# A two-layer hybrid transformer: order of the search passes in a recurrence, of chunk decays, and of the second layer's latent steps

## The chip, the cores and the metric

The kernel is one program on one core of one Trainium2 chip. A core has a matrix engine (TensorE, PE in the rows; PEld is its weight load), VectorE (DVE), ScalarE (ACT), GpSimd (POOL) and SyncE (SP), which issues most transfers. Each engine works through its own queue in order and waits on semaphores that the others raise. The metric is the device time of one execution in microseconds (us); a median of several runs is compared.

## The reference

Two transformer layers over 1024 tokens of width 1024, in fp32. What matters here:

```python
# layer 1: attention over 256 selected tokens, and a recurrence over all of them
score = jnp.einsum('bth,bths->bts', wi, jax.nn.relu(jnp.einsum('bthd,bsd->bths', qi, ik)))
_, sel = lax.top_k(score, topk)
...
w_log = -jax.nn.softplus(-(w0 + jnp.tanh(wd) @ w_decay_up)) - 0.5
decay = jnp.exp(-jnp.exp(w_log.astype(jnp.float32)))
kk = kk / jnp.maximum(jnp.linalg.norm(kk, axis=-1, keepdims=True), 1e-12)
...
S = S * w_t[:, :, None, :] + sa[..., None] * b_t[:, :, None, :] + v_t[..., None] * k_t[:, :, None, :]
...
f = (jax.nn.silu(hf @ w_ffn_gate) * (hf @ w_ffn_up)) @ w_ffn_down
x = x + g_f * rms_norm(f, ffn_post_norm)
# layer 2: latents, normed and turned by positions before they are multiplied up
u = _rmsnorm(h, g_mix_pre[i])
z = u @ w_in[i]
q = (_rmsnorm(q_lat, g_q_lat[i]) @ w_q_up[i]).reshape(bsz, s, N_HEADS, QK_DIM)
kv = (_rmsnorm(kv_lat, g_kv_lat[i]) @ w_kv_up[i]).reshape(bsz, s, N_HEADS, NOPE_DIM + V_DIM)
q_pe = _rope(q_pe, positions)
k_pe = _rope(k_rope[:, :, None, :], positions)
```

## The kernel before

The tokens are cut into eight tiles of 128 (`t` is 0 to 7). The program for each engine is written out by hand in the order in which that engine is to work; a `Signal` counts what an engine has done, and `at(event)` is the count another engine waits for. `Banks` says which event frees a PSUM bank. The change touches two places.

**The recurrence of layer 1 (439 to 883 us).** A tile goes through 33 steps, and a new tile starts every seventh round (`rounds_of`, L1076), so in a round up to five tiles stand at steps 7 apart. Steps 0 to 6 are `front` (decays, keys, transposes), 7 to 20 `free` (inverting triangular blocks by doublings), 21 to 32 `state` (the state itself and the output). In each round an engine handles the oldest tile first. All small front matrices share PSUM bank 7: two low-rank products `low` (steps 0, 1; DVE adds a row to them: `sig`, `aa`), `cum` (step 2; ACT makes `Pm` and `Pi`, DVE `Pe`), `tot` (step 3; ACT makes the chunk decay `PC`, L1542), four transposes (steps 5 and 6), and two products of the state steps, `out gate` (step 30) and the transposed output `yT` (step 32, L1350), which waits until bank 7 is free. In step 2 DVE makes `mx` (L1482, raw rows plus GpSimd's `mixed`) and then `Pe` (L1484, which waits for ACT's `Pi`). In step 3 DVE makes `kk` (L1489), ACT squares it into `tmp` (L1540), DVE sums the squares (L1491), GpSimd takes the power `norm` (L1570), and in step 4 DVE goes on with the norm (L1499), `kk` and `arow`, `rrow`, `krow` and `bonus` (L1503 to L1512). Products of 64x64 blocks then give `MK` (L1251).

The selection of 256 tokens is a search for a threshold by bits. It is a generator, `best_rows`, of 223 passes: first counting passes, one for each of six tiles and each candidate (tiles 5 to 7: DVE compares, L802, and ACT sums, L820, from a generator `best_sums` of its own; tiles 2 to 4: DVE counts alone, L806), then for each tile four passes that make the mask: signs, count and ties (L873, L875, L876), a scan (L879), a limit (L882), the mask (L885). 172 passes have run when the recurrence starts, so 27 counting passes and the 24 of the masks are left. `rwkv_vector` and `rwkv_scalar` put three passes ahead of each round's work, which ends them in round 16. Attention needs the masks much later.

**End of layer 1 and the latents of layer 2 (2025 to 2166 us).** `post_*` norms the feed-forward's output rows of a tile, adds the residual, norms again, and TensorE transposes the tile (`post_turn`, L2182); `post_out_vector` and `post_out_scalar` (L2196, L2210) copy four of eight blocks each to `hT2`. Tiles 0 to 3 have been summed earlier: their transposes are copied first, and then `tail_vector` and `tail_scalar` take tiles 4 to 7. `lat2_tensor` transposes tiles 0 to 3, makes `q` blocks 0 to 3 (L2448), transposes tiles 4 to 7, makes `q` blocks 4 to 7, transposes the positions into bank 0, makes `k` blocks 0 to 7, transposes the normed `q` latents (L2477), and goes on with the product `q2` (L2654). A `q` block whose `t` is a multiple of four waits for the copies of its whole group of four. On DVE `lat2_vector` runs the norm of `q` (L2500 to L2506, 3072 columns), then copies the positions out of bank 0 (L2538), the `k` rows, the angles, the norms of `k` in two halves, and then the `qlT` copies of the even tiles (L2567), for which `q2` waits.

Of the kernel before, what the change touches and what calls it, by code (L numbers as in the profile page):

```python
# [1073 lines left out]


def rounds_of():  # L1076

    for g in range(STEP * (NT - 1) + LAST):
        yield g, [(t, g - STEP * t) for t in range(NT) if 0 <= g - STEP * t < LAST]
# [386 lines left out]
def front_vector(v, K, t, j):  # L1466
# [3 lines left out]
    if j in (0, 1):  # L1470
# [8 lines left out]
        v.tensor_tensor((sig, aa)[j], bank(K, 7), rowB[:, (W0_ROW, A0_ROW)[j], :], ADD).then_inc(*V.up(("low", t, j)))  # L1479
    if j == 2:  # L1480
        v.wait_ge(*G.at(("mixed", t)))
        v.tensor_tensor(mx, mx, K.prev[:, 0:1024], ADD).then_inc(*V.up(("mx", t)))  # L1482
        v.wait_ge(*S.at(("Pi", t)))
        v.scalar_tensor_tensor(Pe, sig, 0.5 * E05, bank(K, 7), MUL, ADD).then_inc(*V.up(("Pe", t)))  # L1484
    if j == 3:
# [29 lines left out]
def front_scalar(s, K, t, j):  # L1515
# [18 lines left out]
    if j == 3:  # L1534
        s.wait_ge(*V.at(("Pe", t)))
        s.activation(K.Pes[t % 3], K.Pes[t % 3], ACT.Exp, bias=K.mask("shift")[:, 2:3]).then_inc(*S.up(("Pe", t)))
        if t:
            s.wait_ge(*V.at(("bonus", t - 1)))
        s.wait_ge(*V.at(("kk", t)))
        s.activation(K.tmp, K.kk, ACT.Square).then_inc(*S.up(("kk", t)))  # L1540
        s.wait_ge(*T.at(("tot", t)))
        s.activation(K.PCs[:, t % 4, :], p[:, 0:8], ACT.Exp, bias=K.mask("shift")[:, 3:4]).then_inc(*S.up(("PC", t)))  # L1542
    if j in (5, 6):
# [50 lines left out]
def rwkv_tensor(pe, K):  # L1594
    rwkv_start(pe, K)
    pe.wait_ge(*K.D["mk"].at("mk"))
    for _, tiles in rounds_of():
        for t, r in tiles:
            if r >= STATE:
                state_tensor(pe, K, t, r - STATE)  # L1600
            elif r >= FREE:
                free_tensor(pe, K, t, r - FREE)
            else:
                front_tensor(pe, K, t, r)


def rwkv_vector(v, K):
    rwkv_start(v, K)
    v.memset(K.H, 0.0).then_inc(*K.V.up(("H", 0, 0)))
    for g, tiles in rounds_of():  # L1610
        if g < BEST_ROUNDS:
            for _ in range(3):
                next(K.best, None)
        if g == BEST_ROUNDS:
            for _ in K.best:
                pass
        for t, r in tiles:
            if r >= STATE:
                state_vector(v, K, t, r - STATE)
            elif r >= FREE:  # L1620
                free_vector(v, K, t, r - FREE)
            else:
                front_vector(v, K, t, r)


def rwkv_scalar(s, K):
    rwkv_start(s, K)
    s.wait_ge(*K.D["mk"].at("mk"))
    for g, tiles in rounds_of():
        if g < BEST_ROUNDS:  # L1630
            for _ in range(3):
                next(K.sums, None)
        if g == BEST_ROUNDS:
            for _ in K.sums:
                pass
        for t, r in tiles:
# [4 lines left out]
            else:  # L1641
                front_scalar(s, K, t, r)


# [601 lines left out]

def tail_vector(v, K, P):

    for n in range(4, NT + 3):
        if n < NT:  # L2250
            post_mean(v, K, P, n)
        if 5 <= n <= NT:
            post_sum(v, K, P, n - 1)
# [5 lines left out]

def tail_scalar(s, K, P):  # L2260
    for n in range(4, NT + 4):
        if n < NT:
            post_square(s, K, P, n)
        if 5 <= n <= NT:
            post_square2(s, K, P, n - 1)
# [171 lines left out]
def lat2_block(pe, K, key, t):  # L2437
# [3 lines left out]
    w = K.wlat[0 if key == "q" else 1]  # L2441
    if t % 4 == 0:
        pe.wait_ge(*D["w0" if key == "q" else "w1"].at(("lat2", key)))
        for E in (V, S):
            pe.wait_ge(*E.at(("hT", "p2", t + 3)))
    pe.wait_ge(*B.free(t))
# [81 lines left out]
def lat2_vector(v, K):  # L2528
# [5 lines left out]
    for h in range(2):  # L2534
        v.wait_ge(*S.at(("lat2", "q", 4 * h + 3)))
    lat2_norm(v, K, ("q",), slice(0, 8), 0, 384, "q normed")
    v.wait_ge(*T.at("pos"))
    v.tensor_copy(K.pos, bank(K, 0)[:, 0:8]).then_inc(*V.up("pos"))  # L2538
    lat2_rows_vector(v, K, "k", HALVES[0])
    v.wait_ge(*V.own())  # L2540
# [20 lines left out]
    lat2_rows_vector(v, K, "k", HALVES[1])  # L2561
    v.wait_ge(*S.at(("lat2", "k", 7)))
    lat2_norm(v, K, ("k", 1), HALVES[1], 384, 256, ("k normed", 1))
    for t in range(0, NT, 2):
        v.wait_ge(*T.at(("qlT", t)))
        for j in range(3):
            v.tensor_scalar(K.qlT[:, j, t * 128:(t + 1) * 128], bank(K, t)[:, j * 128:(j + 1) * 128], col(K, "q_lat", j), None,  # L2567
                            MUL).then_inc(*V.up(("qlT", t)))
    cos3, sin3 = [K.trig[:, i, :].rearrange("p (t j) -> p t j", t=8) for i in range(2)]
    ra, rb = K.sq2[:, :, 0:16], K.sq2[:, :, 16:32]  # L2570
# [546 lines left out]
def vector_program(v, K):  # L3117
# [10 lines left out]
    rows_vector(v, K, "down", (NM,), P2_ROWS[0])  # L3128
    for t in range(4):
        post_out_vector(v, K, K.posts["p2"], t)  # L3130
    tail_vector(v, K, K.posts["p2"])
    K.V.mark(("end", "p2"))
# [15 lines left out]
def scalar_program(s, K):  # L3148
# [9 lines left out]
    rows_scalar(s, K, "down", (NM,), P2_ROWS[1])  # L3158
    for t in range(4):
        post_out_scalar(s, K, K.posts["p2"], t)  # L3160
    tail_scalar(s, K, K.posts["p2"])
    K.S.mark(("end", "p2"))
# [156 lines left out]
```

## Time and profile before

| | us |
|---|---|
| median of 3 runs | 3829.42 (3828.99 to 3829.85) |
| the profiled execution, own time | 3827.32 |
| its span | 3826.0 |
| PE busy | 3473.7 (91%) |
| DVE busy | 1779.5 (47%) |
| ACT busy | 917.6 (24%) |
| POOL busy | 345.7 (9%) |

The chain that ended last lies on PE for 75% of the span, on DVE for 8% and on ACT for 3%. In a profile row the time is the start from the span's beginning, then the duration, the engine, the line in the kernel, the output and the inputs, and in square brackets how long the engine sat idle before it and what ended that. A fp32 matmul stands as two records or more, so xN on PE is twice the program's count or more. PEclk is the granted clock as a share of 2.4 GHz. In tenths, the PE row of the page is 6 to 7 at its start, falls to 4 to 7 around the recurrence's first fifth, and is 9 almost everywhere after the middle.

### The profile page before, as it was taken

The page shows a single profiled execution, that of the slowest core. Times are in us where ns is not written, and L with a number is a line of the kernel's source. Part 1 is how long each engine was busy: PE and PEld are TensorE (multiplying, and loading weights), DVE is VectorE, ACT ScalarE, POOL GpSimd, SP SyncE. Part 2 cuts the span into 40 slices and gives each one's busy share as a digit, 9 for nine tenths or more (in the row PEclk, how much of TensorE's full clock was granted, in tenths as well). Part 3 has the DMA queues.
Part 4 walks back from the last instruction along what each step waited for, and adds up shares of the span by engine and source line. Part 5 has one row for each costly group of instructions (what it writes and reads, how often), then busy time and mean ns, then how long its engine had stood idle before and what let it go on. Part 6 is the DMA issues. An engine that isn't in the chain of part 4 may idle for free.

```text
span 3826.0 us, 51800 instructions
## 1 busy us (share of the span) xinstructions
PE 3473.7 (91%) x21830; PEld 2725.6 (71%) x21846; DVE 1779.5 (47%) x2886; ACT 917.6 (24%) x1666; POOL 345.7 (9%) x277
## 2 busy tenths in 40 slices
PE   6989658887889899999997898999999999999998
PEld 3757447674667688888885676886667788887877
DVE  2258886653335622223453444532226544444556
ACT  2146523332332500000122233100004211111112
POOL 0000156661000000000000000000000000000000
PEclk8999778998999999999999999999999999999999
DMA  6156301110011311112231100111124111113434
GB/s 202 43 67 209 127 18 52 36 41 12 17 56 61 116 55 48 47 50 83 94 132 57 34 1 23 50 28 50 37 90 132 55 50 45 50 45 115 143 105 149
DMA packets 216071, 270.22 MB, mean 71 GB/s; under 512 B 11068, under 2 KB 176226, under 8 KB 215587
## 3 DMA queue, kind: packets, MB, share of 16 engines
q1 hardware_dynamic: 210555, 247.87, 20.3%
q10 hardware_dynamic: 3192, 11.17, 1.6%
q0 software_dynamic: 2096, 7.87, 0.5%
q8 instruction: 175, 2.87, 0.3%
q14 instruction: 53, 0.43, 0.0%
HBM read 232.80 MB, written 34.08 MB: 70 GB/s over the span
## 4 chain that ended last, share of the span: by engine, by line
PE 75%; DVE 8%; ACT 3%; issue 2%; POOL 0%; DMA 0%; DVEq 0%; ACTq 0%; POOLq 0%
PE psum L1934 17%; PE psum L1936 17%; PE psum L1938 17%; PE psum L2951 3%; PE psum L1174 3%; PE psum L1706 2%; PE psum L1729 2%; PE psum L2800 2%; PE psum L2448 2%; PE psum L2654 2%; PE psum L2822 2%; PE psum L2811 1%; PE psum L1717 1%; PE psum L1192 1%; PE psum L1760 0%
## 5 line engine op out<-in xcount | busy, mean ns | idle before, releaser
L1934 PE MATMUL psum<-hT_hi,wcut_lo 128*128 128x512 f32 x1856 | 588.9, 394 | 16.8 <-DVE hT_lo L1973 16.8
L1938 PE MATMUL psum<-hT_lo,wcut_hi 128*128 128x512 f32 x1856 | 582.0, 390 | 0.0
L1936 PE MATMUL psum<-hT_hi,wcut_hi 128*128 128x512 f32 x1856 | 581.9, 390 | 0.0
L1934 PEld LDWEIGHTS psum<-hT_hi,wcut_lo 128*128 128x128 f32 x1856 | 350.0, 189 | 96.7 <-DVE hT_lo L1973 17.9
L1938 PEld LDWEIGHTS psum<-hT_lo,wcut_hi 128*128 128x128 f32 x1856 | 349.8, 188 | 73.4
L1936 PEld LDWEIGHTS psum<-hT_hi,wcut_hi 128*128 128x128 f32 x1856 | 350.1, 189 | 72.7
L1916 DVE CAST wcut_hi<-raw 128x1024 fp32r<-128x1024 f32 x256 | 176.9, 691 | 475.0 <-PE psum L1938 450.5
L1934 PE MATMUL psum<-wcut_hi,xcut_lo 128*128 128x512 f32 x1120 | 348.1, 392 | 19.0 <-DVE xcut_lo L2052 13.8
L1936 PE MATMUL psum<-wcut_hi,xcut_hi 128*128 128x512 f32 x1120 | 346.7, 391 | 0.0
L1938 PE MATMUL psum<-wcut_lo,xcut_hi 128*128 128x512 f32 x1120 | 346.5, 391 | 0.0
L1033 POOL TENSOR_TENSOR st<-st,nhalf 128x1 f32<-128x1 f32 (+2 forms) x78 | 62.0, 802 | 3046.3 <-DVE st L674 3046.3
L1918 DVE TENSOR_TENSOR wcut_lo<-raw,wcut_hi 128x1024 fp32r<-128x1024 f32 x256 | 313.8, 1226 | 8.8
L1934 PEld LDWEIGHTS psum<-wcut_hi,xcut_lo 128*128 128x128 f32 x1120 | 211.3, 189 | 64.9 <-DVE xcut_lo L2052 15.7
L1936 PEld LDWEIGHTS psum<-wcut_hi,xcut_hi 128*128 128x128 f32 x1120 | 211.6, 189 | 44.4
L1938 PEld LDWEIGHTS psum<-wcut_lo,xcut_hi 128*128 128x128 f32 x1120 | 211.3, 189 | 44.1
L506 PE MATMUL psum<-slot,hT 128*128 128x256 f32 (+1 forms) x1024 | 223.4, 378 | 4.3 <-DMA slot<-in_w_in 4.3
L506 PEld LDWEIGHTS psum<-slot,hT 128*128 128x128 f32 x1024 | 192.9, 192 | 33.8 <-issue 5.9
L2023 ACT ACTIVATE xcut_hi<-fS 128x512 fp32r<-128x512 f32 x88 | 55.0, 632 | 329.8 <-PE psum L1938 325.8
L2354 ACT ACTIVATE fS<-psum 128x1024 f32<-128x1024 f32 x22 | 22.7, 1030 | 427.6 <-PE psum L1938 427.6
L2345 DVE TENSOR_TENSOR fS<-fS,psum 128x1024 f32<-128x1024 f32 x22 | 26.9, 1221 | 190.9 <-PE psum L1938 190.9
L820 ACT ACTIVATE counted<-counted 128x1024 bf16<-128x1024 bf16 (+2 forms) x99 | 92.9, 941 | 48.2 <-DVE counted L802 48.2
L2800 PEld LDWEIGHTS psum<-Vv,pTb 128*128 128x128 f32 x576 | 73.9, 198 | 29.7 <-DVE pTb L2841 10.2
(434 smaller groups left out, 4629.8 us busy)
## 6 DMA issues: line engine op xcount, KB each, us to landing
raw<-in_w_ffn_down SPq DMA_DIRECT2D x88, 512.0 KB, 3.5
raw<-in_w_ffn_up SPq DMA_DIRECT2D x66, 512.0 KB, 3.8
slot<-in_ada_w SPq DMA_DIRECT2D x24, 1024.0 KB, 11.4
raw<-in_w_in SPq DMA_DIRECT2D x28, 512.0 KB, 5.4
raw<-in_w_ffn_gate SPq DMA_DIRECT2D x22, 512.0 KB, 3.8
slot<-in_w_in SPq DMA_DIRECT2D x8, 1024.0 KB, 6.0
raw<-in_w_out SPq DMA_DIRECT2D x16, 512.0 KB, 3.5
x_one<-xrow SPq DMA_DIRECT2D x16, 512.0 KB, 2.7
```

Source lines behind the costliest of these rows:

```text
L506: mm = pe.matmul(p[:, 0:n], K.hT[:, k, t * 128:(t + 1) * 128], w[:, k, 0:n], start=k == 0, stop=k == 7, skip_group_check=True)
L820: s.activation(a, a, ACT.Copy, accum_out=K.top[:, 0, t - 2:t - 1]).then_inc(*K.S.up(("counted", n, t)))
L1174: mm = pe.matmul(b0[par][half(c), cols64(q, o)], lhs(c, q, par), rhs(c, q, par), start=start, stop=stop, skip_group_check=True)
L1706: mm = pe.matmul(bank(K, 6)[:, 0:128], K.ckv2[:, b, :], K.pT[i][:, b, :], start=b == 0, stop=b == t, skip_group_check=True)
L1729: mm = pe.matmul(p[:, o:o + n], K.qa[h % 2][:, t * 128:(t + 1) * 128], K.ckvT2[:, o:o + n], start=True, stop=t < 2, skip_group_check=True)
L1916: v.tensor_copy(hi, raw).then_inc(*K.V.up())
L1918: v.tensor_tensor(lo, raw, hi.bitcast(F), SUB).then_inc(*K.V.up(("cut", name, n)))
L1934: pe.matmul(outs[i], al, bs[i][0], start=start, stop=False, skip_group_check=True)
L1936: pe.matmul(outs[i], ah, bs[i][0], start=False, stop=False, skip_group_check=True)
L1938: mm = pe.matmul(outs[i], ah, bs[i][1], start=False, stop=stop, skip_group_check=True)
L2800: mm = pe.matmul(p[:, h * 64:(h + 1) * 64], K.pT2[i][:, b, :], K.Vv[:, b, h * 64:(h + 1) * 64], start=b == 0, stop=b == t, skip_group_chec ...
L2951: mm = pe.matmul(bank(K, b, 2)[:, h], K.wo[q % 2][j][:, k, :], xT[:, k, h], start=k == 0, stop=k == 3, skip_group_check=True)
```

## The change

1. Recurrence: the 51 passes come behind each round's work, no longer ahead of it, two a round up to round 20 and one a round from 21 to 29, on DVE and on ACT alike.
2. `rwkv_tensor` no longer has TensorE wait for the end of the stage before (`rwkv_start`); the single events remain.
3. Step 2 on DVE: `Pe` ahead of `mx`. Step 3 on ACT: `PC` ahead of the square `tmp`.
4. Tail: the copies of tiles 0 to 3 stand between the norm steps of tiles 4 to 7. Every latent block waits for the copies of its own tile alone.
5. Latents on DVE: the positions' copy ahead of the norm of `q`, and the `qlT` copies ahead of the norm of `k`'s second half.

```diff
+def best_steps(g):
+    return 2 if g < 21 else 1
...
     if j == 2:
+        v.wait_ge(*S.at(("Pi", t)))
+        v.scalar_tensor_tensor(Pe, sig, 0.5 * E05, bank(K, 7), MUL, ADD).then_inc(*V.up(("Pe", t)))
         v.wait_ge(*G.at(("mixed", t)))
         v.tensor_tensor(mx, mx, K.prev[:, 0:1024], ADD).then_inc(*V.up(("mx", t)))
-        v.wait_ge(*S.at(("Pi", t)))
-        v.scalar_tensor_tensor(Pe, sig, 0.5 * E05, bank(K, 7), MUL, ADD).then_inc(*V.up(("Pe", t)))
...
         s.activation(K.Pes[t % 3], K.Pes[t % 3], ACT.Exp, bias=K.mask("shift")[:, 2:3]).then_inc(*S.up(("Pe", t)))
+        s.wait_ge(*T.at(("tot", t)))
+        s.activation(K.PCs[:, t % 4, :], p[:, 0:8], ACT.Exp, bias=K.mask("shift")[:, 3:4]).then_inc(*S.up(("PC", t)))
         if t:
             s.wait_ge(*V.at(("bonus", t - 1)))
         s.wait_ge(*V.at(("kk", t)))
         s.activation(K.tmp, K.kk, ACT.Square).then_inc(*S.up(("kk", t)))
-        s.wait_ge(*T.at(("tot", t)))
-        s.activation(K.PCs[:, t % 4, :], p[:, 0:8], ACT.Exp, bias=K.mask("shift")[:, 3:4]).then_inc(*S.up(("PC", t)))
...
 def rwkv_tensor(pe, K):
-    rwkv_start(pe, K)
...
     for g, tiles in rounds_of():
-        if g < BEST_ROUNDS:
-            for _ in range(3):
-                next(K.best, None)
...
+        if g < BEST_ROUNDS:
+            for _ in range(best_steps(g)):
+                next(K.best, None)
...
-def tail_vector(v, K, P):
+def tail_vector(v, K, P, outs=False):
     for n in range(4, NT + 3):
         if n < NT:
             post_mean(v, K, P, n)
+            if outs:
+                post_out_vector(v, K, P, n - 4)
...
-    if t % 4 == 0:
+    if t == 0:
         pe.wait_ge(*D["w0" if key == "q" else "w1"].at(("lat2", key)))
-        for E in (V, S):
-            pe.wait_ge(*E.at(("hT", "p2", t + 3)))
+    for E in (V, S):
+        pe.wait_ge(*E.at(("hT", "p2", t)))
...
-    lat2_norm(v, K, ("q",), slice(0, 8), 0, 384, "q normed")
     v.wait_ge(*T.at("pos"))
     v.tensor_copy(K.pos, bank(K, 0)[:, 0:8]).then_inc(*V.up("pos"))
+    lat2_norm(v, K, ("q",), slice(0, 8), 0, 384, "q normed")
...
     lat2_rows_vector(v, K, "k", HALVES[1])
-    v.wait_ge(*S.at(("lat2", "k", 7)))
-    lat2_norm(v, K, ("k", 1), HALVES[1], 384, 256, ("k normed", 1))
     for t in range(0, NT, 2):
         v.wait_ge(*T.at(("qlT", t)))
...
+    v.wait_ge(*S.at(("lat2", "k", 7)))
+    lat2_norm(v, K, ("k", 1), HALVES[1], 384, 256, ("k normed", 1))
```

ACT's copies and sums (`tail_scalar`, `best_sums`) move in the same way as DVE's. Line numbers in the order rows below are those of each kernel; after the change the same statements stand 4 to 8 lines further down.

DVE's queue in rounds 16 to 18, where the masks' passes (L873 to L885) stand among the front steps (`kk`, `sm`, `Pe`) and the doublings (`TX`); a minus is the kernel before, a plus the changed one:

```order
+L1265 TENSOR_TENSOR TX<-psum,mk 128x512
+L1487 SCALAR_TENSOR_TENSOR Pe<-sig,psum 128x512
+L1489 TENSOR_TENSOR mx<-mx,prev 128x1024
 L879 SCALAR_TENSOR_TENSOR rank<-tied,top 128x512
-L1260 TENSOR_TENSOR TX<-psum,mk 128x512
-L1489 TENSOR_TENSOR kk<-mx,rowB 128x512
-L1491 TENSOR_REDUCE sm<-tmp 128x8
-L1494 SCALAR_TENSOR_TENSOR tmp<-aa,rowB 128x512
-L1496 SCALAR_TENSOR_TENSOR krow<-tmp,mx 128x512
 L882 SCALAR_TENSOR_TENSOR tied<-rank,tied 128x512
+L1265 TENSOR_TENSOR TX<-psum,mk 128x512
+L1494 TENSOR_TENSOR kk<-mx,rowB 128x512
```

The passes of the 512-column tile stood in rounds 10 and 11 and stand in 16 and 17, behind the round's own work, and `Pe` stands ahead of `mx`.

ACT's queue at step 3 of a front tile, before:

```order
L1536 ACTIVATE Pe<-Pe,mk 128x512
L1540 ACTIVATE tmp<-kk 128x512
L1542 ACTIVATE PC<-psum,mk 128x8
L1276 ACTIVATE XX<-psum 128x1024
L1400 ACTIVATE Y<-psum 128x2x4x64
```

and after:

```order
L1541 ACTIVATE Pe<-Pe,mk 128x512
L1543 ACTIVATE PC<-psum,mk 128x8
L1547 ACTIVATE tmp<-kk 128x512
L1281 ACTIVATE XX<-psum 128x1024
L1405 ACTIVATE Y<-psum 128x2x4x64
```

`PC`, which frees bank 7, no longer stands behind the square of `kk`.

DVE's queue in the latents, before:

```order
L2514 COPY lat<-psum 128x384 x2
L2500 TENSOR_TENSOR sqb<-lat 128x3072
L2502 TENSOR_REDUCE st<-sqb 128x8
L674 TENSOR_SCALAR st<-st 128x8
L2506 TENSOR_TENSOR lat<-lat,st 128x8x384
L2538 COPY pos<-psum 128x8
L2514 COPY lat<-psum 128x288 x2
```

and after:

```order
L2522 COPY lat<-psum 128x384 x2
L2545 COPY pos<-psum 128x8
L2508 TENSOR_TENSOR sqb<-lat 128x3072
L2510 TENSOR_REDUCE st<-sqb 128x8
L674 TENSOR_SCALAR st<-st 128x8
L2514 TENSOR_TENSOR lat<-lat,st 128x8x384
L2522 COPY lat<-psum 128x288 x2
```

The positions' copy, which frees bank 0 for the first `k` block, has moved ahead of the norm of `q`.

## Rows read from the trace of the kernel before

**Rows 1.** Windows of the recurrence: us, busy PE PEld DVE ACT POOL, clock, DMA.

```profile
439.40:483.10 43.70, 15.09 (x95) 8.74 (x95) 33.96 (x65) 18.31 (x36) 17.05 (x10) 0.50 0.18 66
483.10:537.00 53.90, 27.71 (x448) 21.54 (x448) 50.40 (x64) 9.97 (x16) 24.31 (x16) 0.66 0.09 30
537.00:585.60 48.60, 33.62 (x781) 30.26 (x782) 36.52 (x34) 13.75 (x21) 32.18 (x17) 0.83 0.11 35
585.60:627.30 41.70, 36.70 (x927) 32.32 (x928) 28.86 (x34) 14.76 (x23) 30.93 (x20) 0.88 0.12 41
```

**Rows 2.** Groups of DVE instructions, 490 to 556 us: count, busy us, mean ns, idle.

```profile
L879 DVE TENSOR_TENSOR_SCAN rank<-tied,top 128x384 f32<-128x384 bf16 (+5 forms) x6 | 11.2, 1870 | 0.2
...
L876 DVE TENSOR_SCALAR tied<-scores,top 128x384 bf16<-128x384 f32 (+5 forms) x6 | 5.1, 850 | 0.0
...
L1482 DVE TENSOR_TENSOR mx<-mx,prev 128x1024 f32<-128x1024 f32 x1 | 1.2, 1216 | 0.0
```

**Rows 3.** Timeline of DVE in rounds 8 to 16.

```profile
489.25 0.69 DVE L1479 TENSOR_TENSOR aa<-psum,rowB 128x512 f32<-128x512 f32 x1 [0.31 <-PE psum L1440]
...
505.48 0.68 DVE L1489 TENSOR_TENSOR kk<-mx,rowB 128x512 f32<-128x512 f32 x1
...
514.39 0.17 DVE L1499 TENSOR_SCALAR sm<-sm 128x8 f32<-128x8 f32 x1
...
548.73 2.59 DVE L879 TENSOR_TENSOR_SCAN rank<-tied,top 128x1024 f32<-128x1024 bf16 x1
...
553.50 2.17 DVE L885 SCALAR_TENSOR_TENSOR maskb<-over,tied 128x1024 bf16<-128x1024 bf16 x1
```

**Rows 4.** Timeline of ACT in rounds 2 and 3.

```profile
454.90 1.06 ACT L820 ACTIVATE counted<-counted 128x1024 bf16<-128x1024 bf16 x1 [3.75 <-DVE counted L802]
...
457.72 0.71 ACT L1536 ACTIVATE Pe<-Pe,mk 128x512 f32<-128x512 f32 x1
```

**Rows 5.** Timeline of DVE in round 23.

```profile
598.19 0.69 DVE L1484 SCALAR_TENSOR_TENSOR Pe<-sig,psum 128x512 f32<-128x512 f32 x1 [0.34 <-ACT Pi L1533]
```

**Rows 6.** Timeline of all engines, rounds 37 to 39, with a later front tile.

```profile
686.73 1.99 DVE L1482 TENSOR_TENSOR mx<-mx,prev 128x1024 f32<-128x1024 f32 x1
...
692.53 1.67 DVE L1391 TENSOR_TENSOR Y<-Y,ysq 128x512 f32<-128x512 f32 x1 [1.52 <-ACT XX L1276]
...
697.43 0.25 ACT L1542 ACTIVATE PC<-psum,mk 128x8 f32<-128x8 f32 x1
...
697.83 1.09 PE L1350 MATMUL psum<-ident,Y 128*128 128x128 f32 x4 [4.45 <-ACT PC L1542]
...
698.32 2.14 POOL L1570 TENSOR_TENSOR sm<-sm,cst 128x8 f32<-128x8 f32 x1 [3.00 <-DVE sm L1491]
...
704.08 0.69 DVE L1260 TENSOR_TENSOR TX<-psum,mk 128x512 f32<-128x512 f32 x1 [4.39 <-PE psum L1174]
```

**Rows 7.** What TensorE waited for ahead of L1350: us, times.

```profile
  ACT PC L1542: 17.8, 4
```

**Rows 8.** Timeline of the latents.

```profile
2034.53 22.57 PE L2448 MATMUL psum<-wlat,hTb 128*128 128x384 f32 x64 [1.91 <-ACT hTb L2210]
...
2070.42 20.88 PE L2448 MATMUL psum<-wlat,hTb 128*128 128x384 f32 x64 [1.43 <-ACT hTb L2210]
...
2104.20 34.12 PE L2448 MATMUL psum<-wlat,hTb 128*128 128x288 f32 x128 [12.75 <-DVE pos L2538]
...
2143.75 3.19 DVE L2567 TENSOR_SCALAR qlT<-psum,cols 128x128 f32<-128x128 f32 x12
...
2147.04 17.64 PE L2654 MATMUL psum<-slot,qlT 128*128 128x384 f32 x48 [6.09 <-DVE qlT L2567]
```

**Rows 9.** Windows of the latents, columns as in group 1.

```profile
2104.20:2108.00 3.80, 3.79 (x8) 2.80 (x9) 0.00 (x0) 0.00 (x0) 0.00 (x0) 0.50 0.00 0
2108.00:2112.00 4.00, 4.00 (x14) 2.93 (x14) 0.46 (x1) 0.00 (x0) 0.00 (x0) 0.76 0.01 4
2147.00:2151.00 4.00, 3.96 (x7) 2.22 (x8) 1.57 (x6) 0.00 (x0) 0.00 (x0) 0.51 0.64 219
```

More of the change, by code:

```diff
@@ L1610, in rwkv_vector @@
     for g, tiles in rounds_of():
-        if g < BEST_ROUNDS:
-            for _ in range(3):
-                next(K.best, None)
-        if g == BEST_ROUNDS:
-            for _ in K.best:
-                pass
         for t, r in tiles:
@@ L1623, in rwkv_vector @@
                 front_vector(v, K, t, r)
+        if g < BEST_ROUNDS:
+            for _ in range(best_steps(g)):
+                next(K.best, None)
+        if g == BEST_ROUNDS:
+            for _ in K.best:
+                pass
 def rwkv_scalar(s, K):
@@ L1629, in rwkv_scalar @@
     for g, tiles in rounds_of():
[L1630 to L1635, printed above, removed]
         for t, r in tiles:
@@ L1642, in rwkv_scalar @@
                 front_scalar(s, K, t, r)
+        if g < BEST_ROUNDS:
+            for _ in range(best_steps(g)):
+                next(K.sums, None)
+        if g == BEST_ROUNDS:
+            for _ in K.sums:
+                pass
 def rwkv_pool(g, K):
@@ L2257, in tail_vector, with tail_scalar @@
             post_out_vector(v, K, P, n - 3)
-def tail_scalar(s, K, P):
+def tail_scalar(s, K, P, outs=False):
     for n in range(4, NT + 4):
@@ L2263, in tail_scalar @@
             post_square(s, K, P, n)
+            if outs:
+                post_out_scalar(s, K, P, n - 4)
         if 5 <= n <= NT:
@@ L3128, in vector_program @@
     rows_vector(v, K, "down", (NM,), P2_ROWS[0])
-    for t in range(4):
-        post_out_vector(v, K, K.posts["p2"], t)
-    tail_vector(v, K, K.posts["p2"])
+    tail_vector(v, K, K.posts["p2"], True)
     K.V.mark(("end", "p2"))
@@ L3158, in scalar_program @@
     rows_scalar(s, K, "down", (NM,), P2_ROWS[1])
-    for t in range(4):
-        post_out_scalar(s, K, K.posts["p2"], t)
-    tail_scalar(s, K, K.posts["p2"])
+    tail_scalar(s, K, K.posts["p2"], True)
     K.S.mark(("end", "p2"))
```

## The prediction

> **What bounds the kernel now.** I read the page first (what ended last), then the windows of the two places that the change touches, then the timelines inside them; everything else in the kernel keeps its order, so it should keep its time. The recurrence is cut into pieces of seven rounds, one new tile each. The second piece takes 53.9 us, of which DVE is busy 50.40, and the third 48.6; the fourth takes only 41.7 although it carries more matmuls than either [rows 1]. What the first three have and the fourth lacks is the search. So DVE bounds rounds 7 to 16 and the dependences between engines bound the later ones. The mask passes are six groups of instructions, 5.1 to 11.2 us each and 43.6 us together [rows 2], all between 490 and 556 us. In the latents nothing is busy for long: TensorE waits 12.75 us for a copy of eight columns that stands behind a norm in DVE's queue, and 6.09 us for the `qlT` copies that stand behind another [rows 8].
>
> **Rounds 0 to 6.** TensorE is at half clock and nearly idle, DVE is busy 33.96 of 43.7 us [rows 1]. Ahead of `Pe`'s exponent ACT waits 3.75 us for a comparison and then sums for 2.8 us (454.90 to 457.72) [rows 4]; the same sums stand once more ahead of the first transposes' copy. Now two sums follow `mx` and two follow `bonus`, each with a wait for DVE's comparison, so part of this stays. The counts ahead of the first step 4 (about 2 us) fall to two of three. I take -6. The bounds are 0 and -10, the time in which DVE is idle.
>
> **Rounds 7 to 13.** This piece loses about 30 us of DVE work: the 43.6 of the masks less eight instructions that ran after 537 us, at 1.2 to 2.6 us each [rows 2, 3]. It gains counting passes, about 9. DVE then has some 29 us and is no bound; the piece's own dependences are, and they can take no more than the 41.7 us of the fourth piece, which has a state tile on top; I take 35. What is exposed of the new passes: 16.2 us now lie between `aa` and `kk` and 8.9 between `kk` and the norm [rows 3], and one pair of passes stands in each gap, the pair in round 11 with ACT's sums ahead of the copies of transposes. That is about 5 us. Sum 40 against 53.9: -14. The bounds are -19 (nothing exposed) and -5.
>
> **Rounds 14 to 20.** The old mask work here was 43.6 - 30 = 14 us, some 11 of it on the path. Now 14 passes of 384 to 768 columns stand here, some 19 us. Those of rounds 15, 19 and 20 fall into waits of DVE; those of 14, 16, 17 and 18 do not in full, about 8. -3, bounds -11 and +5.
>
> **Rounds 21 to 29.** Here are the nine widest passes, with a scan of 2.59 us and a mask of 2.17 us [rows 3], and one of three instructions: about 20 us where none were. DVE is idle for 12.8 us of this piece [rows 1], and half of it is in the right rounds (22, 27, 29). 9 us exposed. And `mx` moves behind `Pe`: `Pe` waits for `Pi` anyway [rows 5], `mx` used that wait, and behind it costs 1.99 us [rows 6] ahead of `kk`. +11, bounds +2 and +22.
>
> **The chunk decay.** With a fifth tile under way, `yT` (L1350) waits 4.45 us for bank 7, that is for `PC`, which stands behind the square of `kk` [rows 6]. It happens four times, 17.8 us [rows 7]. With `PC` first, the bank is free before `Y` is ready (692.53 + 1.67 = 694.2), and L1350 starts at about 694.3 instead of 697.83. `mx` behind `Pe` now fills DVE's wait of 1.52 us ahead of `Y` and hangs over by 0.5. So TensorE gains about 3.1, and `TX` comes at 701 instead of 704.08. What is late next is GpSimd's power: it ends at 698.32 + 2.14 = 700.5, plus the same 0.5. Both meet within a us, so 3.3 each and -13. Bounds 0 and -15.
>
> The recurrence: -6 - 14 - 3 + 11 - 13 = -25. TensorE's missing fence at the start is inside the -6, since the first sum waits for DVE no earlier than before.
>
> **Tail and `q` blocks.** TensorE waits 1.91 us for the copies of four tiles, and 1.43 us in the second group [rows 8]. Both waits go, as a block needs its own tile's copies alone, and a `q` block of over 5 us (22.57 / 4) gives the next tile's copies time. ACT and DVE now do the norms of tiles 4 to 7 between the copies; the third and fourth block must not be kept waiting, and by my count copy 3 is ready just when it is needed. -4, bounds 0 and -5.3.
>
> **Positions ahead of the norm.** The wait of 12.75 us becomes the copy of the last `q` row and of the positions, about 1.1: -11.7. The norm then runs beside the `k` blocks. These ran at clock 0.50 for 3.8 us and at 0.76 for 4 [rows 9] after the wait; without it 3.8 x 0.5 + 4 x 0.24 = 2.9 us go too. **`qlT` ahead of the second norm.** DVE's twelve copies take 3.19 us and ACT's the same beside them, so the wait of 6.09 us [rows 8] shrinks to about 1.3: -4.8. The norm moved behind them is needed only after `q2`, 17.64 us [rows 8]. The four us at 0.51 that follow [rows 9] should partly go: -1, bounds 0 and -2. The latents: -4 - 11.7 - 2.9 - 4.8 - 1 = -24.4.
>
> **Sum.** -25 - 24.4 = -49.4: own time 3827.3 - 49.4 = 3777.9. The median of the runs was 2.1 above the profiled execution, so 3780.
>
> **Rivals.** (a) *The spread passes hide nothing.* Each lengthens its round by its own duration, since rounds are chains and the passes stand at every round's end on both engines. For: DVE's idle time is small pieces. Against: the wait ahead of `TX` alone is 4.39 us [rows 6]. It would cost 8 + 9 more in rounds 14 to 29 and 5 in 7 to 13: +22, 3802. (b) *The decay frees nothing*, because `Y`, the state or GpSimd is as late as `PC`: +13, 3793. Against it speaks `Y`'s end at 694.2. (c) *GpSimd's neighbourhood.* `mx` takes 1.2 us in one place [rows 2] and 1.99 in another where GpSimd works beside it [rows 6]; the fourth piece has 30.93 us of GpSimd work where the second had 24.31 [rows 1]. If each of nine passes and each `mx` there is stretched by 0.8 to 1 us, +9, 3789. The Trainium skill (SBUF — State Buffer, Who interferes with whom) says that a DVE instruction with two SBUF inputs and a GpSimd instruction that reads SBUF shut each other out for a whole instruction; the two rows on `mx` agree with it. (d) *The passes hide in full*, in rounds 14 to 29: -12, 3768. (e) *Slower:* the passes tear holes into TensorE's work. Its clock falls to half after waits (0.50 after the 12.75 us) [rows 8, 9], and in rounds 7 to 27 it stood at 0.66, 0.83 and 0.88 [rows 1]. At 0.50 throughout, its busy time there would grow by 27.71 x 0.32 + 33.62 x 0.66 + 36.70 x 0.76 = 59 us. All of it on the path would beat the gain of 49: 3839. It decides only if five sixths of the 59 are exposed, and the passes that leave rounds 7 to 13 speak against it, as TensorE waits less there.
>
> That the change doesn't do what it says is not left open for the two long waits: the queues in the order rows show both.
>
> **How the numbers follow.** Forecast 0.60; (a) 0.12; (b) 0.08; (c) 0.08; (d) 0.08; (e) 0.04. The forecast's own spread is about 13 us to either side, from the bounds of rounds 0 to 29. The range 3764 to 3802 holds the forecast, (b), (c), (d) and the near half of (a), and leaves out some 2 in 10. A measurement of this kernel can tell about 0.2% (8 us) from no change. Faster by more: 0.95; within: 0.01; slower: 0.04.
>
> **What would show it.** In the changed kernel's trace: the second piece (from `MK` of one tile to the next) at about 40 us, the fourth at 50 or more; TensorE's wait for `PC` ahead of L1350 gone and the pieces from 627 us on 3 us shorter each, four of them, with GpSimd's power the last ahead of step 4; the first `k` block some 1 us behind the last `q` block and at full clock; `q2` about 4 us behind the last `k` block. It would be wrong if the fourth piece grew by over 20 us, if the clock in rounds 7 to 27 fell, or if a stretch outside the two places changed.

## The result, and the profile after

The changed kernel takes 3810.74 us (median of 5 runs, 3807.57 to 3813.72), the kernel before 3829.42: ratio 0.9952, 95% interval 0.9937 to 0.9966. That is 18.7 us faster where 49 were forecast, and outside the range of 3764 to 3802. The profiled execution took 3813.68 (span 3812.4), 13.6 less than that of before.

Windows of the recurrence, cut at `MK` as in [rows 1], columns as there:

```profile
439.40:481.40 42.00, 13.04 (x93) 8.23 (x93) 28.27 (x45) 12.50 (x24) 16.39 (x10) 0.50 0.18 70
481.40:531.30 49.90, 26.92 (x447) 21.82 (x448) 38.49 (x55) 15.97 (x28) 24.35 (x16) 0.65 0.09 33
531.30:580.10 48.80, 35.45 (x783) 31.07 (x783) 43.56 (x46) 13.96 (x21) 28.46 (x17) 0.79 0.10 35
580.10:630.50 50.40, 38.92 (x927) 34.17 (x928) 43.42 (x47) 14.77 (x23) 34.66 (x20) 0.83 0.10 34
```

The second piece fell by 4 us, not 14, the third stayed, the fourth grew by 8.7. DVE is busy for only 38.49 of the second piece's 49.90 us, and yet it is long. Of what TensorE waited for from 627 to 900 us (total, times, longest) these are the first two lines and the one for `PC`, which was 17.8 us in [rows 7]:

```profile
PE psum L1466 <- DVE Pe L1511: 11.1, 4, 3.0
PE psum L1355 <- DVE Y L1396: 9.7, 3, 7.8
...
PE psum L1355 <- ACT PC L1543: 0.9, 2, 0.4
```

PE and DVE in the latents, answering to [rows 8]:

```profile
2035.95 20.84 PE L2456 MATMUL psum<-wlat,hTb 128*128 128x384 f32 x64
...
2068.46 21.11 PE L2456 MATMUL psum<-wlat,hTb 128*128 128x384 f32 x64
...
2090.50 31.28 PE L2456 MATMUL psum<-wlat,hTb 128*128 128x288 f32 x128 [0.77 <-DVE pos L2545]
...
2125.93 15.72 PE L2662 MATMUL psum<-slot,qlT 128*128 128x384 f32 x48 [1.53 <-ACT qlT L2602]
```

Two of the four waits are gone and two have shrunk, to 0.77 and 1.53. At the end of the 48 matmuls of `q2` in the last row (2141.65 against 2164.68) the changed kernel is 23.0 us ahead, although it came into the tail 3.5 us late: the latents gave 26.5. But at the end of the span it is only 13.6 ahead. The loss of 9.4 lies in layer 2, behind those matmuls, in code that was not touched.

Each experiment is told below by two figures. The first is the median against that of before in the same session (3827.0 to 3829.7). The second is called "last `MK`": the start of the last tile's `MK`, counted from DVE's first instruction of the recurrence, less the same in the kernel before (378.6 us); in the changed kernel it is +1.4. Single executions of one kernel differ by some 10 us end to end (once, with the decay alone, by 34 us at a mean clock of 0.90 for 0.95), so for the recurrence the second figure is the sharper one. But it comes from one profiled execution of each kernel, and it has a spread of its own. The three kernels below whose recurrence is that of before (the latents, the positions' copy and the `qlT` copies) have +0.3, -0.2 and -2.2, and two that share another recurrence have -5.8 and -9.0. Differences under some 3 us are therefore not told apart by it.

### The profile page after: what moved, and what is told of

It is laid out like the page before. It is cut to its first block, busy times and chain, and to the rows that moved or that the text cites. A ratio compares the mean times of both kernels' runs of the same rounds, so it can differ in the third digit from the quotient of the medians.

```text
span 3812.4 us, 51806 instructions
## 1 busy us (share of the span) xinstructions
PE 3484.8 (91%) x21830; PEld 2735.9 (72%) x21846; DVE 1791.5 (47%) x2886; ACT 918.1 (24%) x1666; POOL 344.0 (9%) x277
## 4 chain that ended last, share of the span: by engine, by line
PE 75%; DVE 8%; ACT 3%; issue 2%; POOL 0%; DMA 0%; DVEq 0%; ACTq 0%
PE psum L1938 18%; PE psum L1940 17%; PE psum L1942 17%; PE psum L2959 3%; PE psum L1179 2%; PE psum L1710 2%; PE psum L2456 2%; PE psum L1733 2%; PE psum L2808 2%; PE psum L2830 2%; PE psum L2662 2%; PE psum L2819 1%; PE psum L1721 1%; PE psum L1197 1%; PE psum L2675 0%
## 5 line engine op out<-in xcount | busy, mean ns | idle before, releaser
L1938 PEld LDWEIGHTS psum<-hT_hi,wcut_lo 128*128 128x128 f32 x1856 | 350.6, 189 | 96.9 <-DVE hT_lo L1977 17.9
L1942 PEld LDWEIGHTS psum<-hT_lo,wcut_hi 128*128 128x128 f32 x1856 | 350.4, 189 | 73.6
L2353 DVE TENSOR_TENSOR fS<-fS,psum 128x1024 f32<-128x1024 f32 x22 | 26.9, 1221 | 190.9 <-PE psum L1942 190.9
```

The lines of the kernel that those rows point to most:

```text
L1938: pe.matmul(outs[i], al, bs[i][0], start=start, stop=False, skip_group_check=True)
L1942: mm = pe.matmul(outs[i], ah, bs[i][1], start=False, stop=stop, skip_group_check=True)
```

## The experiments: which part of the change did what

**The latents and the tail alone** (parts 4 and 5 of the change on the kernel before).

> The kernel before with the tail's and the latents' part of the change alone (parts 4 and 5), the recurrence untouched. All theories expect that the product q2 starts 20 to 22 us earlier than before, as the changed kernel's trace shows these steps at work. Theory A (the gain of the latents is given back later to TensorE's half-clock stretches, whose places vary): the total is only 12 to 18 us below before. Rival B (the latents' gain lasts, and the recurrence's part of the change makes the kernel slower and takes it back): 22 to 26 us below before.

3809.45 against 3827.34, ratio 0.9949 (0.9933 to 0.9965): -18 us. `q2` starts 25.2 us earlier. The latents are the whole gain of the changed kernel. The profiled execution is 27.1 us ahead at the end of the same 48 matmuls and 17.9 at the end of the span, so they lose 9 us by themselves: theory A.

**The recurrence alone** (parts 1, 2 and 3).

> The kernel before with the recurrence's part of the change alone (parts 1, 2 and 3). The prediction gave these parts -25 us. Theory A (the passes that are spread cost as much as the chunk decay gives): +1 to +5 us against before, attention starting some 4 us later. Rival (the loss of the changed kernel lies elsewhere, and this part works as predicted): -20 to -25 us.

3830.29, ratio 1.0008 (0.9999 to 1.0017); last `MK` +0.4: theory A. Where the prediction had -25, nothing was gained.

**The positions' copy alone, and the `qlT` copies alone.**

```diff
-    lat2_norm(v, K, ("q",), slice(0, 8), 0, 384, "q normed")
     v.wait_ge(*T.at("pos"))
     v.tensor_copy(K.pos, bank(K, 0)[:, 0:8]).then_inc(*V.up("pos"))
+    lat2_norm(v, K, ("q",), slice(0, 8), 0, 384, "q normed")
```

> The kernel before with the positions' copy ahead of the norm of q as the only edit. The prediction gave it -11.7 for the wait and -2.9 for the cold clock, -14.6 us. Both theories expect the first k block 11 to 13 us earlier and q2 13 to 16 earlier. Theory A (half-clock stretches behind it fall otherwise and give part back): 5 to 12 us below before at the end. Rival (what is won here lasts): 13 to 16 below.

> The kernel before with the qlT copies ahead of the norm of k's second half as the only edit. The prediction gave it -4.8 and -1 for the clock. Theory A: q2 starts 4.5 to 5 us earlier, and the end is anywhere from 0 to 8 us below before, as TensorE's half-clock stretches fall. Rival (what is won lasts): 5 to 6 below before, with no half-clock stretch changed.

Positions: 14.8 us less between tail and `q2` (forecast 14.6), at the end a ratio of 0.9982 (0.9972 to 0.9992), some 6 us. `qlT`: `q2` starts 4.6 us earlier after the tail, at the end 0.9999 (0.9989 to 1.0008), nothing that can be measured. One place where the gain goes is seen ahead of layer 2's output product. The kernel before:

```profile
2421.31 2.00 PE L2800 MATMUL psum<-Vv,pTb 128*128 128x64 f32 x16 [1.16 <-DVE pTb L2841]
2423.15 1.04 PE L2811 MATMUL psum<-ident,Lgb 128*128 128x128 f32 x8
2425.05 2.00 PE L2800 MATMUL psum<-Vv,pTb 128*128 128x64 f32 x16 [0.85 <-DVE pTb L2841]
2426.85 0.70 PE L1934 MATMUL psum<-hT_hi,wcut_lo 128*128 128x512 f32 x2
```

and the changed kernel, the same work:

```profile
2401.49 2.00 PE L2808 MATMUL psum<-Vv,pTb 128*128 128x64 f32 x16 [1.16 <-DVE pTb L2849]
2403.32 1.68 PE L2819 MATMUL psum<-ident,Lgb 128*128 128x128 f32 x8
2405.86 3.67 PE L2808 MATMUL psum<-Vv,pTb 128*128 128x64 f32 x16 [0.85 <-DVE pTb L2849]
2409.29 1.20 PE L1938 MATMUL psum<-hT_hi,wcut_lo 128*128 128x512 f32 x2
```

The waits are the same to a hundredth; the matmuls behind them take 3.67 for 2.00. The clock there, before and then after:

```profile
2424.00:2428.00 4.00, 3.15 (x23) 2.79 (x22) 3.70 (x4) 1.37 (x2) 0.00 (x0) 1.00 0.00 0
```

```profile
2405.00:2409.00 4.00, 3.15 (x16) 3.15 (x15) 3.89 (x4) 0.00 (x0) 0.00 (x0) 0.50 0.00 0
2409.00:2413.00 4.00, 4.00 (x12) 3.23 (x12) 3.06 (x6) 2.95 (x3) 0.00 (x0) 0.50 0.53 157
```

That is 1.2 GHz for 2.4. This one place takes back 4.3 to 4.4 us in the profiles of all eight kernels that have the positions' copy moved, the one with it alone among them, and nothing in the other twelve, the kernel with `qlT` alone among them. Summed over layer 2 up to the down product (2140 to 2860 us) the clock took 14.0 us of TensorE's busy time before (busy times one minus clock, in windows of 4 us) and 21.6 after, a difference of 7.6 us beside the 9.4 lost. From 2347 to 2424 us of the kernel before, the two traces stay 19.9 to 19.2 us apart, so TensorE did the same work at the same pace ahead of this place; what decides is not shown by these traces.

## The experiments: the passes

**Spread as in the change, alone; three a round but behind it; spread but ahead of the round.** The edits are `best_steps` and the place of its loop.

> The kernel before with the search's passes spread (part 1) as the only edit: two a round to round 20 and one to round 29, behind each round's work. The prediction gave it -6 - 14 - 3 + 9 = -14 us. Theory A (passes beside GpSimd's work are stretched, DVE's busy time between 439 and 640 us grows by some 10 us, and hardly any of it is hidden): +6 to +12 us. Rival (the swap of Pe and mx, and not the passes, makes the later pieces long): -8 to -14 us.

> The kernel before with its passes still three a round, but behind the round's work and no longer ahead of it. Theory A (what costs is that passes come beside GpSimd's work of the front steps and that there are more rounds with passes): within 3 us of before, the fourth piece 41.7. Rival (the place behind the round, not the spreading, costs): as much above before as the spread kernel, +3 to +6 us.

> The kernel before with two passes a round to round 20 and one to round 29, but ahead of the round's work as before. Theory A (spreading costs by itself, wherever in the round): +3 to +8 us, fourth piece 50 us. Rival (only the place behind the round costs): -8 to 0 us, as the second piece falls and the fourth stays near 44.

**No pass ahead of round 30** (the loop takes none there, and all 51 ahead of round 30).

> The kernel before with no search pass in rounds 0 to 29 and all 51 in one block ahead of round 30, so that the first four pieces show what the recurrence takes without them. The prediction used 35 us for the second piece's own dependences (bound 41.7). Theory A (the spread passes were nearly hidden and the forecast went wrong on the piece itself): second piece 41 to 46 us. Rival (the forecast of 35 was right and the changed kernel's 49.9 is 15 us of exposed passes): 34 to 37 us. Both: third and fourth piece 40 to 43, the total 20 to 45 us above before, because the block lies on the path.

| passes | pieces 2, 3, 4, 5, us | exposed in 1 to 5 | DVE's time on them | last `MK` | ratio |
|---|---|---|---|---|---|
| none before round 30 | 38.7, 38.1, 40.2, - | 0 | 62.7 | +14.8 | |
| before: three, ahead | 53.9, 48.6, 41.7, 47.4 | 38.5 | 73.6 | 0 | |
| three, behind | 54.5, 53.9, 41.7, 47.4 | 45.4 | 82.6 | +6.9 | 1.0017 (1.0008 to 1.0026) |
| 2 and 1, ahead | 42.5, 48.2, 51.3, 51.7 | 36.6 | 76.2 | -1.9 | 0.9995 (0.9985 to 1.0004) |
| 2 and 1, behind | 47.4, 50.4, 49.5, 51.5 | 43.4 | 82.1 | +4.7 | 1.0006 (0.9996 to 1.0017) |

"Exposed" is each piece less that of the first row (the first piece, some 32 us without passes, by the start of its `MK`; the fifth against 47.4). "DVE's time on them" is the sum of the durations of the passes' 105 records on DVE. Three things follow. The second piece without passes takes 38.7, outside both ranges of the expectation (41 to 46, and 34 to 37), so both parts of the forecast's 40 were too low. Spreading by itself gains nothing that these figures can tell: 36.6 us exposed for 38.5. And behind the round costs 7 us against ahead of it, whichever way the passes are spread. Behind round g is the same place in the queue as ahead of round g+1: the change delays every pass by one round, and which operations of the other engines it meets changes. The same 105 records take 6 to 9 us longer there. The spread alone cost a little less than its theory A had said (medians +4.6 us). Three a round behind went with its rival and beyond it (+7.5). The spread ahead went with its rival in total (-1.5), but its fourth piece is 51 us, as its theory A had it. The kernel with all passes in a lump came out at 3839.69 (one run), 12 us above before and not 20 to 45: the lump lengthens its piece by 53 us where the old place exposed 38.5.

DVE's passes in the kernel spread behind the round:

```profile
485.73 2.26 DVE L859 SCALAR_TENSOR_TENSOR top<-top 128x6 f32<-128x6 f32 x1
488.03 2.91 DVE L802 TENSOR_SCALAR counted<-scores,top 128x1024 bf16<-128x1024 f32 x1
490.86 1.21 DVE L1260 TENSOR_TENSOR RR<-psum,mk 128x1024 f32<-128x1024 f32 x1
...
506.88 0.17 DVE L859 SCALAR_TENSOR_TENSOR top<-top 128x6 f32<-128x6 f32 x1
507.08 1.64 DVE L802 TENSOR_SCALAR counted<-scores,top 128x1024 bf16<-128x1024 f32 x1
```

and GpSimd in that kernel at the first three:

```profile
485.63 2.34 POOL L1564 TENSOR_TENSOR prev<-prev,mx 128x1024 f32<-128x1024 f32 x1
488.05 2.34 POOL L1566 TENSOR_TENSOR prev<-prev,muB 128x1024 f32<-128x1024 f32 x1
490.35 1.72 POOL L1568 TENSOR_TENSOR prev<-prev,vrow 128x512 f32<-128x512 f32 x1
```

In that kernel's trace the operation on six columns takes 2.26 us and ends when GpSimd's first operation does (487.97). The comparison starts with the second (488.05 to 490.39) and ends 0.55 us behind it, 2.91 us for the 0.75 that it takes alone. Which of the two starts first matters: at 506.88 the six columns start 0.03 us ahead of a GpSimd operation (506.91 to 508.18) and take 0.17, and the comparison behind them, which starts during it, takes 1.64. The prediction's sentence from the Trainium skill (SBUF — State Buffer, Who interferes with whom) spoke of two-input instructions; the same section names `tensor_scalar` among those that can take the shared pair, and the rows on L802 agree.

**The same two schedules with GpSimd's mixing cut to 8 columns.**

> The kernel before with GpSimd's five mixing operations of steps 0 and 1 cut from 1024 or 512 columns to 8 (the mixing with the previous token is left out for the other columns). With it GpSimd is out of VectorE's way for some 9 us in each piece. Both theories expect a gain, 1 to 4 us in each of the first three pieces. It is the base for the next kernel.

> The kernel with the passes spread behind the round, and GpSimd's five mixing operations of steps 0 and 1 cut to 8 columns in the same way (the same part is left out). With full GpSimd work the spreading moved the last MK from 818.1 to 822.7, +4.5 us. Theory C (rival (c) of the prediction: passes beside GpSimd's work are stretched, and that is the cost of spreading them behind the round): with the small GpSimd work the spread kernel is even with or ahead of its base, -10 to 0 us by the last MK. Rival (the passes lie on the path by their own durations): +3 to +6 as with full work.

Last `MK` -23.8 and -26.2 (pieces 49.8, 45.6, 41.6, 45.6 and 43.0, 42.6, 46.7, 48.9). With GpSimd's work there, spreading behind the round costs 4.7; without it, it gains 2.3. DVE's time on the passes is 63.2 and 66.8 us here, for 73.6 and 82.1. Theory C and rival (c) are borne out: a difference of 7 us, more than the spread of the figure, goes with GpSimd's work. The edit also shortens what DVE waits for from GpSimd (`mixed`), and the two are not told apart. The 37 to 45 us that stay exposed in the table are passes that lie on the path. (End to end, one run each, the two took 3795.95 and 3806.05. Between 790 and 1400 us TensorE loses 8 to 9 us more to the half clock in the second than in the first; why is not shown.)

## The experiments: the decay, the swap and a better kernel

**`PC` ahead of the square, alone.**

> The kernel before with the chunk decay ahead of the square on ScalarE as the only edit. The prediction gave it -13 us (-15 to 0). Theory A (TensorE's wait ahead of the transposed output moves on to Y and GpSimd's power is late next, so that a tile gains 1.5 to 2.5 us): -6 to -10 us, with the wait of 17.8 us for the decay gone. Rival (b) of the prediction (it frees nothing): -1 to +1. If the loss in the changed kernel comes only from the passes, -13 in full is the third possibility.

3822.23 against 3827.34, ratio 0.9992 (0.9975 to 1.0009), which end to end is not told from no change; last `MK` -5.8. The kernel below that adds the latents has the same code for the recurrence, and there it is -9.0, with 45.4, 45.7, 45.4 and 45.4 us in the four late pieces for 47.2, 45.5, 47.2 and 45.4. The prediction had 13. The first late piece of the two kernels, with the columns of [rows 1]:

```profile
627.98:675.15 47.17, 39.44 (x935) 33.24 (x936) 31.05 (x36) 16.06 (x25) 33.69 (x22) 0.89 0.11 36
```

```profile
627.65:673.01 45.36, 36.95 (x935) 31.02 (x936) 31.01 (x36) 15.86 (x25) 33.66 (x22) 0.96 0.11 37
```

The work is the same, and the piece takes 1.8 us more at a mean clock of 0.89 than at 0.96. The place in the kernel with the latents from which 3.3 us a tile were to come:

```profile
743.70 0.68 DVE L1260 TENSOR_TENSOR TX<-psum,mk 128x512 f32<-128x512 f32 x1
744.58 1.23 DVE L1499 TENSOR_SCALAR sm<-sm 128x8 f32<-128x8 f32 x1 [0.20 <-POOL sm L1570]
745.85 0.20 DVE L1501 RECIPROCAL sm<-sm 128x8 f32<-128x8 f32 x1
746.09 1.59 DVE L1503 TENSOR_TENSOR kk<-kk,sm 128x512 f32<-128x512 f32 x1
747.78 1.78 DVE L1506 SCALAR_TENSOR_TENSOR Pe<-kk,Pe 128x512 f32<-128x512 f32 x1
```

`TX` comes 4 us earlier in its piece and the norm is the last to arrive, both as forecast. But at the moment GpSimd has the norm ready it starts its product for the bonus, and DVE's eight columns take 1.23 us for 0.17 and `kk` 1.59 for 0.69. In the late pieces of the kernel before, where `TX` came 3 to 4 us behind the norm, they took 0.17 and 0.69. The two tiles of the kernel before in which the norm was the last to arrive (at 566.8 and 606.0) show the longer times too; the second is:

```profile
605.98 1.23 DVE L1499 TENSOR_SCALAR sm<-sm 128x8 f32<-128x8 f32 x1 [0.20 <-POOL sm L1570]
607.24 0.20 DVE L1501 RECIPROCAL sm<-sm 128x8 f32<-128x8 f32 x1
607.48 1.60 DVE L1503 TENSOR_TENSOR kk<-kk,sm 128x512 f32<-128x512 f32 x1
```

Behind the last `MK` the kernel with the decay takes 3.7 us more up to DVE's next norm of `Y` than the kernel before (26.9 for 23.2). Windows of the kernel before there:

```profile
818.00:822.00 4.00, 3.31 (x135) 3.17 (x130) 3.21 (x4) 1.02 (x1) 2.57 (x3) 1.00 0.99 371
822.00:826.00 4.00, 1.91 (x15) 1.01 (x15) 1.23 (x1) 0.00 (x0) 3.92 (x4) 1.00 1.07 293
826.00:830.00 4.00, 4.00 (x115) 3.31 (x115) 1.40 (x3) 0.60 (x1) 0.95 (x2) 1.00 0.15 56
```

of the kernel with the decay:

```profile
813.00:817.00 4.00, 3.31 (x135) 3.17 (x130) 3.21 (x4) 1.02 (x1) 2.56 (x3) 1.00 0.99 371
817.00:821.00 4.00, 1.40 (x14) 0.72 (x13) 0.80 (x1) 0.00 (x0) 3.92 (x4) 0.93 1.07 299
821.00:825.00 4.00, 4.00 (x26) 1.73 (x26) 0.43 (x1) 0.60 (x1) 0.29 (x1) 0.50 0.13 51
```

and of the kernel with only the `qlT` copies moved, whose recurrence is that of before:

```profile
824.70:828.70 4.00, 4.00 (x29) 1.84 (x29) 0.30 (x1) 0.60 (x1) 0.28 (x1) 0.50 0.15 60
```

TensorE waits 2.8 us (3.3 with the decay, 3.2 with the `qlT` copies) for nothing that the profile shows, and stays at full clock in the first and falls to half in the other two. So this loss is not the decay's doing; it falls one way or the other in code that is the same up to there.

**`Pe` ahead of `mx`, alone.**

> The kernel before with Pe ahead of mx on VectorE (part of 3) as the only edit. The prediction gave it +2 us a tile with a front beside state steps. Theory A (mx loses the wait for Pi that hid it and lies ahead of Y, whose end TensorE's L1350 waits for only after PC): the pieces from 627 us are 0 to 1 us longer each, since L1350 waits for PC anyway. Rival (the swap is what makes the changed kernel's last pieces no shorter): 1.5 to 2 us longer each, +6 to +10 us in all by the last MK.

One run, 3831.59; theory A. Pieces from 627 us 47.6, 49.3, 47.0, 47.4: 0.0 to 0.2 longer each. Last `MK` +0.2. Alone it costs nothing that can be seen.

**Latents, tail and decay together, with the old passes.**

> The kernel before with the latents' and the tail's part and the chunk decay ahead of the square, but the old order of passes, of Pe and mx, and the old fence: the parts that helped. Theory A: the parts add, -18 and -4 to -5: -22 to -24 us against before, some 4 us better than the changed kernel. Rival (the phase of TensorE's half-clock stretches decides what a gain ahead of them is worth): anywhere from -12 to -28.

3802.65 against 3827.4, ratio 0.9933 (0.9921 to 0.9946): -24.8, 6 us more than the changed kernel gains, though the two intervals overlap (this one ends at 0.9946, the changed kernel's begins at 0.9937).

**The same with the passes spread ahead of the round; and the changed kernel with the old passes.**

> The latents' and the tail's part, the chunk decay ahead of the square, and two passes a round to round 20 and one to round 29, but ahead of the round; Pe behind mx and the fence as before. Theory A (the parts add; passes ahead of the round are worth -1.5 alone): -24.8 - 1.5 = -26 us against before, within 3 us of the kernel with the old passes. Rival (the spread passes come beside the fifth tile and there take back the decay's gain): -18 to -21, as the changed kernel.

> The changed kernel with only the passes as before (three ahead of each round, rounds 0 to 16), so Pe ahead of mx, the decay ahead of the square, no fence, latents and tail as changed. Theory A (the passes behind the round cost 4 to 6 us, the swap 1 to 3): -21 to -25 us against before, that is 3 to 6 better than the changed kernel. Rival (the swap costs as much as the passes): -17 to -20.

3808.27, ratio 0.9936 (0.9924 to 0.9949), last `MK` -6.6; and 3807.13, ratio 0.9949 (0.9936 to 0.9963), last `MK` -6.7. By the gain in the medians the spread passes cost 3 us in one pair and 1 in the other; the intervals of the ratios overlap, so that is not settled end to end. Whether the swap and the missing fence cost anything once the decay is ahead is not shown either: the fifth piece takes 47.3 us with them and 45.4 without, but the kernel with the decay alone, which has neither, takes 47.2.

**GpSimd's product behind the unit keys.** On the latents, the tail and the decay:

```diff
-        g.wait_ge(*V.at(("kn", t)))
+        g.wait_ge(*V.at(("unit", t)))
         g.tensor_tensor(K.tmp, mx[:, 0:512], K.kn[t % 4], MUL).then_inc(*G.up(("rk", t)))
```

> Latents, tail and the chunk decay as in the best kernel so far, and GpSimd's product for the bonus waits for VectorE's unit keys, so that VectorE's four operations behind the norm do not run beside it. Theory A (what took 1.3 of each tile's 3.3 us of gain is VectorE's small operations at 1.27 us for 0.2 beside GpSimd): the norm's operations at 0.2 us again and each later piece 1 to 2 us shorter than 45.4, total -27 to -31 us against before. Rival (the bonus behind it is then late, or TX or TensorE is next): 45 to 46.5, total -23 to -26.

3791.65 against 3827.04, ratio 0.9909 (0.9896 to 0.9923): -35 us, the best kernel of the study and more than either theory allowed. Last `MK` -19.6. Pieces 2 to 8 are 53.1, 45.7, 38.5, 44.8, 44.0, 44.8 and 43.9. The four late ones are 13.4 us shorter than before in sum, the 13 that the prediction had given to the decay; both theories had left out the third and fourth, which are 6 us shorter. The same operations now:

```profile
734.93 0.68 DVE L1260 TENSOR_TENSOR TX<-psum,mk 128x512 f32<-128x512 f32 x1
735.82 0.17 DVE L1499 TENSOR_SCALAR sm<-sm 128x8 f32<-128x8 f32 x1 [0.21 <-POOL sm L1570]
736.03 0.20 DVE L1501 RECIPROCAL sm<-sm 128x8 f32<-128x8 f32 x1
736.26 0.69 DVE L1503 TENSOR_TENSOR kk<-kk,sm 128x512 f32<-128x512 f32 x1
737.06 1.79 DVE L1506 SCALAR_TENSOR_TENSOR Pe<-kk,Pe 128x512 f32<-128x512 f32 x1
```

From `TX` to `Pe` 2.13 us for 4.08. **The same edit alone, and on the changed kernel:**

> The kernel before with GpSimd's product for the bonus waiting for VectorE's unit keys as the only edit; the chunk decay stays behind the square. Theory A (the last to arrive ahead of step 4 in the later pieces is still the chunk decay's bank, as TX comes 3.5 us after the norm): the pieces from 627 us stay at 47 to 49, only the third and fourth, without that wait, are 2 to 3 us shorter, total -4 to -8 us. Rival (GpSimd's neighbourhood and not the decay sets all pieces): 2 us less in each of the seven, -12 to -15.

> The changed kernel with GpSimd's product for the bonus waiting for VectorE's unit keys as the only further edit. Theory A (the same four operations stood beside GpSimd in the changed kernel's late tiles): 6 to 10 us faster than the changed kernel, -25 to -29 against before. Rival (its spread passes and the swap leave the pieces bounded elsewhere): -17 to -21, as the changed kernel.

Alone: 3824.16, ratio 0.9991 (0.9982 to 1.0000), last `MK` -5.9; pieces 2 to 8 are 53.2, 45.7, 38.5, 47.7, 48.9, 47.2 and 47.5. The third and fourth are 3 us shorter, the later ones not at all, as theory A had it; end to end the 3.4 us are at the edge of what can be told. In the later ones the decay still holds bank 7, as TensorE's waits from 627 to 900 us in that kernel show, the same as in [rows 7]:

```profile
PE psum L1350 <- ACT PC L1542: 17.8, 4, 4.5
```

On the changed kernel: 3803.51, ratio 0.9931 (0.9915 to 0.9948), a gain of 24 for 18.7 without, just short of theory A's 25; last `MK` -9.2 for +1.4. So in the late pieces the two waits stand one behind the other: GpSimd's later product alone gives nothing there (+0.4), the decay alone 5.7 to 9.1, and both together 13.4.

## Why the prediction was wrong, step by step

- **The passes, -14 in rounds 0 to 29 (without the swap): this is the largest step that failed.** Alone they have +4.7 by the last `MK`. The next four points take its parts in turn.
- **Rounds 0 to 6, -6:** the changed kernel has -1.5. Spread ahead of the round it would be -4.1; behind it, -2.3.
- **Rounds 7 to 13, -14 (40 us):** 49.9, so -4.0. The step "they can take no more than the 41.7 us of the fourth piece", of which the forecast took 35, was 3.7 too low, and "about 5 us" exposed was 11.2. The argument looked at which gaps the passes stand in on DVE, not at what GpSimd does there.
- **Rounds 14 to 20, -3:** +0.3, within its bounds.
- **Rounds 21 to 29, +11:** the fourth piece is 50.3, as said, +8.6. But the last two of the passes that this term counts, at 632.3 and 638.9 us, stand in the fifth piece. With the passes alone the fourth piece is 7.8 longer and the fifth 4.1, which is 11.9 for the 9 that were forecast without the swap.
- **The chunk decay, -13:** 5.8 and 9.0 by the last `MK` in two kernels with the same recurrence. The bank, `TX` and "GpSimd's power the last ahead of step 4" came as forecast. The step that failed is the price behind it: it took DVE's operations after the norm at what they took while `TX` was late (0.17 and 0.69 us for the first and for `kk`), and beside GpSimd's product they took 1.23 and 1.59. From `TX` to `Pe` that is 4.08 us, for 2.13 with the product behind them. With the product moved, the late pieces gave 13.4. In the changed kernel the four late pieces are 50.6, 45.6, 47.3 and 45.5, only 2 us less than before in sum, where the old passes leave 6 to 9: the first has the last two passes in it (3.3 more than in the changed kernel with the old passes), the third ran at clock 0.89 where 45.4 goes with 0.96.
- **Sum of the recurrence, -25:** +1.4 by the last `MK`, +3.5 by the tail. The failed steps are the term of the passes and, with it, the decay's price.
- **Tail and `q` blocks -4, positions -14.6, `qlT` -4.8 and -1:** measured -5.2, -14.8 and -6.5, together 26.5 for 24.4. The mechanisms and sizes held.
- **"Everything else keeps its order, so it should keep its time":** wrong by 9.4. The order was kept and the clock was not. The last condition of the prediction ("if a stretch outside the two places changed") names it.
- **Rivals:** (c) had the mechanism, and near its size of 9 us: DVE's time on the passes behind the round is 8.5 us longer than before. (a) had a part of it: 43 of their 82 us lie on the path, where the old place had 38 of 74; it had said that nothing is hidden. (b), (d) and (e) did not happen; the clock in the fourth piece fell only from 0.88 to 0.83. The miss of 31 us is 28.5 in the recurrence and 9.4 in layer 2, less 2.1 in the latents, less 5.0 by which the medians and the profiled executions stand differently to each other.

## What to carry to other kernels

When a wait goes, look at what runs on the neighbouring engine at the moment in which the next one ends, and price the operations behind it by a place of the trace where that order already holds; here two tiles of the kernel before had it. Filler work costs in DVE's idle time too where a narrow operation of DVE starts behind a wide one of GpSimd, so its place is to be chosen by GpSimd's timeline too. Two kernels with the same code in a stretch show how far one profiled execution can be trusted there; here they differed by up to 3 us. And a gain of 20 us ahead of an untouched stage is worth 20 only if TensorE's clock in that stage stays; a band for it belongs in the range.

## What was not expected of the hardware

- A DVE operation of 6 or 8 columns that starts just behind a GpSimd operation of 1.3 to 2.3 us takes 1.2 to 2.3 us, for 0.17 alone; started 0.03 us ahead of one it took 0.17. Letting one GpSimd product wait for a later event of DVE was worth 11 us in the kernel that had the latents and the decay, and 3 in the kernel before.
- The same matmuls behind the same waits (1.16 and 0.85 us) ran at 2.4 GHz in twelve kernels and at 1.2 in the eight with the positions' copy moved, one profile each: 4.3 to 4.4 us at one place. What sets it is open. At another place, behind the last `MK`, kernels with the same recurrence fell on either side.
